# Decoder layer on eight cores: the causal mask as rows of the segment matmul, and the norm of y moved from VectorE to ScalarE

### What does this kernel compute?

```python
# mixer, for each prompt; chunks of 128 tokens, 16 heads of 64, 2 groups
acs = cumsum(dt * a)                                  # inside a chunk
seg = acs[..., :, None] - acs[..., None, :]
lmat = exp(where(causal, seg, -inf))                  # 128 x 128 for each head
y = (cb * lmat) @ (x * dt) + c @ state * exp(acs) + x * d_skip
y = y * silu(z)
y_ssm = group_rms_norm(y, ssm_norm_w, n_groups=2)     # y * rsqrt(mean(y^2) + 1e-5) * ssm_norm_w
y_conv = GroupRMSNorm(B * causal_dwconv3(C * h))
out = concat(y_conv, y_ssm) @ w_out
# then LayerNorm, the feed-forward part, LayerNorm
```

### What does the change do?

The mask matmul is taken out. The segment matmul gets 65 more rows (116 in all): 0 where the key comes no later than the query, and a large negative sum elsewhere, built from base-3 digits of the two positions. The multiplication of y by its norm factor goes from VectorE (`y_norm`, scalar-tensor) to ScalarE (`a_yn_of`, identity with a scale for each partition). The weight goes into the eight last 128-column blocks of each of the eight `w_out` tiles: one VectorE operation of 128x1024 for each tile (`scale_wo`), in the program behind the loop; `o_main` waits for it where it waited for the tile's load.

```diff
+STAIR_LO, STAIR_HI = -12, 63
+def stairs():
+    rows = []
+    unit = 1
+    while unit < 128:
+        for b in range(-(-128 // (3 * unit))):
+            a, r = np.zeros(128, np.float32), np.zeros(128, np.float32)
+            seen = set()
+            for i in range(3 * unit * b, min(3 * unit * (b + 1), 128)):
+                digit = (i // unit) % 3
+                seen.add(digit)
+                a[i] = (0.0, -2.0 ** STAIR_LO, -2.0 ** STAIR_HI)[digit]
+                r[i] = (2.0 ** STAIR_HI, 2.0 ** STAIR_LO, 0.0)[digit]
+            if len(seen) > 1:
+                rows.append((a, r))
+        unit *= 3
+    return rows
+NST = len(stairs())
+SEGK = 51 + NST
...
 def seg(c, q):
-                pe.matmul(pb[1], lhsT=segL[c % 2][0:51, :], rhs=segR[q // 2][0:51, (q % 2) * 512:(q % 2 + 1) * 512], start=True, stop=False)
-                pe.matmul(pb[1].rearrange("p (h s) -> p h s", s=128), lhsT=identb[:], rhs=bc(maskb[:].unsqueeze(1), [128, 4, 128]), start=False, stop=True).then_inc(p_sg, 1)
+                pe.matmul(pb[1], lhsT=segL[c % 2][0:SEGK, :], rhs=segR[q // 2][0:SEGK, (q % 2) * 512:(q % 2 + 1) * 512], start=True, stop=True).then_inc(p_sg, 1)
...
 def o_main(p, kd):
                 if p == 0:
-                    pe.wait_ge(d_f[3 + kd], 16)
+                    pe.wait_ge(v_wo, kd + 1)
...
+            def a_yn_of(n, g):
+                act.wait_ge(a_rs, 2 * n + 2)
+                A(yn[:, g * 512:(g + 1) * 512], tA[n % 2][:, g * 512:(g + 1) * 512], AF.Identity, scale=small[:, 2 + g:3 + g]).then_inc(a_yn, 1)
...
 (ScalarE's loop)
                 A(xTb[c % 2], pbb[0]).then_inc(a_xt, 1)
+                if c >= 2:
+                    a_yn_of(c - 2, 0)
                 a_exp_of(c, 2)
+                if c >= 2:
+                    a_yn_of(c - 2, 1)
                 a_cB_of(b)
...
-            def y_norm(n, g):
-                dve.wait_ge(a_rs, 2 * n + 2)
-                if n == 0:
-                    dve.wait_ge(d_late, 32)
-                else:
-                    dve.wait_ge(p_yT, n)
-                stt(half(yn, g), half(tA[n % 2], g), small[:, 2 + g:3 + g], half(snw, g), ALU.mult, ALU.mult).then_inc(v_yn, 1)
+            def scale_wo(kd):
+                dve.wait_ge(d_f[3 + kd], 16)
+                y_rows = wo[kd].rearrange("p (k c) -> p k c", c=128)[:, 8:16, :]
+                tt(y_rows, y_rows, bc(vecs[:, V_SNWCH:V_SNWCH + 8].unsqueeze(2), [128, 8, 128]), ALU.mult).then_inc(v_wo, 1)
...
 (VectorE's loop)
                 gb_of(a)
-                if c >= 2:
-                    y_norm(c - 2, 0)
                 pf_of(b)
-                if c >= 2:
-                    y_norm(c - 2, 1)
...
+            scale_wo(0)
             off_part(15, 0)
             conv_out(31)
             off_part(15, 1)
-            y_norm(14, 0)
-            y_norm(14, 1)
+            scale_wo(1)
             y_add(15, 0)
             s_add(15, 0)
+            scale_wo(2)
             y_add(15, 1)
             s_add(15, 1)
+            scale_wo(3)
...
-            y_norm(15, 0)
-            y_norm(15, 1)
+            scale_wo(4)
+            scale_wo(5)
...
 def res1(p, kd):
+                if g in (1, 2):
+                    scale_wo(5 + g)
...
+                        load(segR[g][51:SEGK, :].rearrange("p (h t) -> p h t", t=128), bc(cst_d[0:NST, C_MR:C_MR + 128].unsqueeze(1), [NST, 8, 128]), d_segc)
+                        load(segL[i][51:SEGK, :], cst_d[0:NST, C_ML:C_ML + 128], d_segc)
```

More of the change, by code:

```diff
@@ L18 @@
 RMS_EPS = 1e-5
-MASKED = -1e30
+STAIR_LO, STAIR_HI = -12, 63
 V_BADA, V_CW, V_CNW, V_SCW, V_SCB = 0, 48, 72, 80, 128
@@ L24 @@
 NV = 222
-C_ID, C_MLE, C_ONES, C_BONES, C_MASK, C_SEL = 0, 128, 256, 384, 512, 640
-NC_ = 656
+C_ID, C_MLE, C_ONES, C_BONES, C_SEL, C_ML, C_MR = 0, 128, 256, 384, 512, 528, 656
+NC_ = 784
+def stairs():
[16 more added lines that the diff above has]
+SEGK = 51 + NST
 def bc(ap, shape):
@@ L63, in build_program @@
     vecs_d = din("vecs", [128, NV])
-    snw_d = din("snw", [128, 1024])
     cst_d = din("consts", [128, NC_])
@@ L98, in build_program @@
         onesb = sb("onesb", [128, 128], BF16)
-        maskb = sb("maskb", [128, 128], BF16)
         selb = sb("selb", [128, NS], BF16)
@@ L144, in build_program @@
         d_wub = [sem(f"d_wub{i}") for i in range(3)]
-        d_vec, u_pl, pre0 = sem("d_vec"), sem("u_pl"), sem("pre0")
+        d_vec, u_pl = sem("d_vec"), sem("u_pl")
         d_w = [sem(f"d_w{i}") for i in range(5)]
@@ L166, in build_program @@
             sem(n) for n in ("a_gcs", "a_bt", "a_cbs", "a_cB", "a_exp", "a_rsc", "a_sqn", "a_rs", "a_xt", "a_sqc", "a_sbf", "a_ym"))
-        v_tA, v_pf, v_cA, v_mod, v_gb, v_yn, v_out, v_ya, v_sa, v_xw = (
-            sem(n) for n in ("v_tA", "v_pf", "v_cA", "v_mod", "v_gb", "v_yn", "v_out", "v_ya", "v_sa", "v_xw"))
+        v_tA, v_pf, v_cA, v_mod, v_gb, a_yn, v_out, v_ya, v_sa, v_xw, v_wo = (
+            sem(n) for n in ("v_tA", "v_pf", "v_cA", "v_mod", "v_gb", "a_yn", "v_out", "v_ya", "v_sa", "v_xw", "v_wo"))
         l_g, l_m, l_dec, l_ncp = (sem(n) for n in ("l_g", "l_m", "l_dec", "l_ncp"))
@@ L196, in build_program @@
         csb3 = r3(csb[:, :], 48)
-        cstage = wf(16400, 272)
+        cstage = wf(16400, 144)
         cTf = r3(wf(16912, 136), 17)
@@ L382, in pe_program @@
                     pe.wait_ge(v_cs, 12)
-                    pe.wait_ge(c_act, 6)
+                    pe.wait_ge(c_act, 5)
                     pe.wait_ge(v_dt, 2)
@@ L441, in po @@
                 if g == 0:
-                    pe.wait_ge(*((a_sbf, m) if m else (v_zero, 4)))
+                    pe.wait_ge(*((a_sbf, m) if m else (v_zero, 6)))
                     if m:
@@ L502, in seg @@
                     if c == 0:
-                        pe.wait_ge(d_segc, 64)
+                        pe.wait_ge(d_segc, 128)
                 if q % 2 == 0:
                     pe.wait_ge(d_sR[q // 2], 16 * (c + 1))
-                pe.matmul(pb[1], lhsT=segL[c % 2][0:51, :], rhs=segR[q // 2][0:51, (q % 2) * 512:(q % 2 + 1) * 512], start=True, stop=False)
-                pe.matmul(pb[1].rearrange("p (h s) -> p h s", s=128), lhsT=identb[:], rhs=bc(maskb[:].unsqueeze(1), [128, 4, 128]), start=False, stop=True).then_inc(p_sg, 1)
+                pe.matmul(pb[1], lhsT=segL[c % 2][0:SEGK, :], rhs=segR[q // 2][0:SEGK, (q % 2) * 512:(q % 2 + 1) * 512], start=True, stop=True).then_inc(p_sg, 1)
             def xT(c):
@@ L519, in yT @@
             def yT(n):
-                pe.wait_ge(v_yn, 2 * n + 2)
+                pe.wait_ge(a_yn, 2 * n + 2)
                 pe.wait_ge(*((a_xt, n + 3) if n <= 13 else (a_ym, n)))
@@ L726, in act_program @@
             A(bonesb[:], cstage[:, 0:128]).then_inc(c_act, 1)
-            A(maskb[:], cstage[:, 128:256]).then_inc(c_act, 1)
-            A(selb[:], cstage[:, 256:272]).then_inc(c_act, 1)
+            A(selb[:], cstage[:, 128:144]).then_inc(c_act, 1)
             A(onesb[:], ones).then_inc(c_act, 1)
@@ L758, in tap0 @@
                 elif u in (2, 3):
-                    act.wait_ge(pre0, 2)
+                    act.wait_ge(v_zero, 4)
                 if u >= 2:
@@ L910, in a_rs_of @@
                 if n >= 1:
-                    act.wait_ge(v_yn, 2 * n)
+                    act.wait_ge(a_yn, 2 * n)
                 A(small[:, 2:4], small[:, 0:2], AF.Ln, scale=1.0 / 512, bias=RMS_EPS).then_inc(a_rs, 1)
@@ L965, in act_program @@
             a_rs_of(14)
+            a_yn_of(14, 0)
+            a_yn_of(14, 1)
             a_ym_of(14)
@@ L971, in act_program @@
             a_rs_of(15)
+            a_yn_of(15, 0)
+            a_yn_of(15, 1)
             a_ym_of(15)
@@ L1124, in dve_program @@
             for i in (4, 5):
-                dve.memset(pre[i][:, 0:3], 0.0).then_inc(pre0, 1)
+                dve.memset(pre[i][:, 0:3], 0.0).then_inc(v_zero, 1)
             u_tile(1)
@@ L1170, in dve_program @@
                     dve.wait_ge(a_dt, 6)
-                    dve.wait_ge(c_act, 8)
+                    dve.wait_ge(c_act, 7)
                     stt(dt_b, dt_a, 0.0, dt_b, ALU.max, ALU.add).then_inc(v_dt, 1)
@@ L1234, in off_part @@
                 dve.wait_ge(p_po, 2 * m + g + 1)
+                if m >= 2:
+                    dve.wait_ge(a_yn, 2 * m - 3 + g)
                 if m == 0:
@@ L1300, in dve_program @@
                 if c == 0:
-                    dve.wait_ge(v_zero, 5)
+                    dve.wait_ge(v_zero, 7)
                 pf_of(a)
@@ L1350, in dve_program @@
             dve.wait_ge(l_m, 64)
-            dve.wait_ge(d_late, 32)
+            dve.wait_ge(d_late, 16)
             tt(pss, sg, sh, ALU.mult).then_inc(v_smp, 1)
@@ L1484, in dve_program @@
                     dve.wait_ge(v_smp, 18)
-                    tt(YSv[:, :, T:NTOK], zs0, bc(vecs[:, V_SNWCH:V_SNWCH + 8].unsqueeze(2), [128, 8, NS]), ALU.mult).then_inc(v_smp, 1)
+                    ts(YSv[:, :, T:NTOK], zs0, 1.0).then_inc(v_smp, 1)
                 if 3 <= j < 11:
@@ L1616, in decay @@
             def decay(m):
```

(14 more changed lines are left out.)

### What did one profiled run look like?

How to read it: one execution, slowest core, us unless ns; L and a number is a source line. 1 busy time by engine, 2 the same in 40 slices (tenths; PEclk the granted TensorE clock), 3 DMA queues, 4 the chain that set the end, 5 groups by cost and what they waited for, 6 DMA issues and landing times.

```text
span 1110.4 us, 21222 instructions; the slowest of 8 cores (1103.4 to 1110.4 us)
## 1 busy us (share of the span) xinstructions
PE 1032.1 (93%) x6728; PEld 536.0 (48%) x6728; DVE 693.5 (62%) x1225; ACT 498.9 (45%) x851; POOL 478.0 (43%) x428
## 2 busy tenths in 40 slices
PE   1389999999999999989999999999999999999993
PEld 1134444444554545534444456555555555554561
DVE  0176956578888888864899664454445444445674
ACT  1175877667777777741433552013101310123454
POOL 2151211057776767754367640444444440012432
PEclk9998999999999999989999999999999999999996
DMA  9995443436555754368872184466565532200113
GB/s 147 243 223 93 126 111 97 112 78 108 110 103 120 143 93 83 78 153 252 224 224 71 20 136 91 99 115 131 118 128 119 123 87 39 39 4 1 77 77 151
DMA packets 94106, 126.23 MB, mean 114 GB/s; under 512 B 9952, under 2 KB 71520, under 8 KB 92336
## 3 DMA queue, kind: packets, MB, share of 16 engines
q0 software_dynamic: 18288, 49.52, 27.3%
q1 hardware_dynamic: 75712, 75.37, 23.6%
HBM read 143.62 MB, written 31.03 MB: 157 GB/s over the span
## 4 chain that ended last, share of the span: by engine, by line
PE 81%; DMA 6%; issue 4%; DVE 4%; ACT 3%; POOL 1%; ACTq 0%; DVEq 0%; SPq 0%; POOLq 0%
PE PS L36 73%; DVE s_W L1097 3%; DMA s_RG<-w_xbc 2%; PE PS L507 2%; PE PS L506 2%; DMA s_YS<-x 2%; DMA s_RG<-w_ada 2%; ACT s_W L720 1%; PE PS L681 1%; PE PS L461 1%; ACT s_U L720 1%; PE PS L458 1%; PE PS L516 1%; DMA s_RG<-w_out 1%; PE PS L523 1%
## 5 line engine op out<-in xcount | busy, mean ns | idle before, releaser
L36 PE MATMUL PS<-s_U,s_RG 128*128 128x512 bf16 (+1 forms) x1424 | 272.7, 338 | 5.8 <-DVE s_U L1094 3.3
L720 ACT ACTIVATE s_W<-PS 128x512 f32<-128x512 f32 (+5 forms) x288 | 165.3, 613 | 168.0 <-PE PS L36 124.1
L1538 POOL TENSOR_TENSOR s_W<-s_W 128x512 bf16<-128x512 f32 (+2 forms) x112 | 164.4, 1486 | 103.5 <-ACT s_W L720 93.0
L36 PE MATMUL PS<-s_YC,s_U 128*128 128x512 bf16 (+3 forms) x911 | 190.9, 346 | 4.0 <-ACT s_W L720 4.0
L1097 DVE SCALAR_TENSOR_TENSOR s_W<-PS,s_mod,s_W 128x512 f32<-128x512 f32 (+3 forms) x192 | 124.9, 659 | 110.2 <-PE PS L36 101.0
L1097 DVE SCALAR_TENSOR_TENSOR s_W<-s_W,s_vecs 128x1024 f32<-128x1024 f32 (+1 forms) x136 | 147.5, 1088 | 51.3 <-ACT s_W L720 42.4
L36 PEld LDWEIGHTS PS<-s_U,s_RG 128*128 128x128 bf16 x1424 | 115.5, 98 | 128.5 <-issue 10.2
L36 PE MATMUL PS<-s_YS,s_U 128*128 128x512 bf16 (+3 forms) x872 | 154.3, 332 | 1.9 <-DVE s_YS L1089 1.9
L720 ACT ACTIVATE s_BC<-PS 128x512 f32<-128x512 f32 (+3 forms) x81 | 41.3, 510 | 228.9 <-PE PS L36 223.7
L36 PE MATMUL PS<-s_YS,s_RG 128*128 128x512 bf16 (+3 forms) x792 | 139.0, 332 | 0.0
L1089 DVE TENSOR_TENSOR s_W<-PS,s_W 128x512 f32<-128x512 f32 (+1 forms) x161 | 103.5, 683 | 41.8 <-PE PS L36 34.9
(11 more groups left out here) (190 smaller groups left out, 1153.9 us busy)
## 6 DMA issues: line engine op xcount, KB each, us to landing
s_RG<-w_ada POOLq DMA_DIRECT2D x24, 512.0 KB, 10.3
s_W<-x SPq DMA_DIRECT2D x5, 2048.0 KB, 13.8
zd<-s_W SPq DMA_DIRECT2D x32, 256.0 KB, 2.3
s_W<-zd SPq DMA_DIRECT2D x32, 256.0 KB, 6.3
s_RG<-w_cv POOLq DMA_DIRECT2D x24, 256.0 KB, 10.3
s_YS<-sts SPq DMA_DIRECT2D x12, 512.0 KB, 6.2
yT<-s_W SPq DMA_DIRECT2D x3, 2048.0 KB, 6.3
s_RG<-sts SPq DMA_DIRECT2D x11, 512.0 KB, 7.6
```

The lines of the kernel that those rows point to most:

```text
L36: last = pe.matmul(out, lhsT=l, rhs=m, start=(i == 0), stop=(i == len(pairs) - 1))
L720: A = lambda out, in_, func=AF.Copy, **kw: act.activation(out=out, in_=in_, func=func, **kw)
L1538: return pool.tensor_tensor(out=out, in0=in0, in1=in1, op=op)
```

### What were the times without the change?

| | before |
|---|---|
| median of 3 runs | 1113.38 us (1113.24 to 1113.87) |
| profiled execution | 1112.03 us, span 1110.4 us (core 3) |
| spans of the cores | 1103.4 to 1110.4 us |
| granted TensorE clock, mean | 0.982 of full speed on core 3 |
| PE matmul busy | 1032.1 us, 93% |
| DVE busy | 693.5 us, 62% |
| ACT busy | 498.9 us, 45% |
| POOL busy | 478.0 us, 43% |

### What did the forecast say?

The prediction took TensorE to set the loop's pace, with ScalarE taking back part of the 27 us saving. From 1113.4 us it took 19 off for the loop and added 7 behind it: 1101 us, range 1091 to 1109.

### Did it help?

Change in run time: +0.9%.

The changed kernel takes 1123.84 us (median of 4 runs, 1122.47 to 1124.21), the kernel before 1113.53 us beside it: a ratio of 1.009, 95% interval 1.0073 to 1.0108. It is 10.3 us slower. The profiled execution took 1122.47 us, with a span of 1120.9 us on core 1.

A forecast was written before the change was run, and what follows sets the result against it.

The forecast's parts named there:

- The saving on TensorE: In the loop: one 116-row matmul for two saves about 0.42 us a segment step, 1.7 a chunk, 27 us in all.
- ScalarE takes part of it back: In the loop: two more ScalarE operations of some 0.7 us a chunk; 15.4 us a chunk expected, 19 us saved.
- VectorE, 1.5 us a chunk lighter, doesn't bind: In the loop: VectorE, 1.5 us a chunk lighter, would not set the pace.
- The cost behind the loop: Behind the loop: output projection waits for VectorE's scalings, additions and a lower clock; 7 us lost.
- The sum: Whole kernel: 1113.4 us, less 19 in the loop, plus 7 behind it, gives 1101 us.
- a loss: Whole kernel: slower than before by over 0.2%, given a chance of 0.08.

### Why was the prediction wrong?

Two of VectorE's operations matter here. xw is the product of x and its decay, 128x1024 with both operands in SBUF, the last operation of each chunk. A scaling multiplies one w_out tile by the norm's weight, also 128x1024 from SBUF; a unit of the output projection waits for the scaling of its tile.

The main cause of the 10.3 us: the eight scalings cost some 20 us behind the loop (with them left out the kernel took 1103.5 us, with them 1123.8 us), and the loop, which should have paid for that, gave 11 us and not 26, because xw stood behind runs of GpSimd for 5.68 us in place of 1.22 us in five chunks. With GpSimd's gate (y times silu(z)) cut to 16 of 512 columns and the rest left as it was the loop fell from 254.2 to 239.7 us, xw took 1.22 us, and the kernel took 1100.9 us (ratio to the kernel before 0.9913), while the same cut in the kernel before showed no gain (ratio 0.9993, 0.9981 to 1.0005).

- **The saving on TensorE, put at 0.42 us for each segment step and 27 us in all: right.** The 116-row matmul takes 0.22 us from start to next start, its weights are loaded 0.21 us ahead of it, and the loop with TensorE near full is 25.5 us shorter (265.2 to 239.7 us).
- **"ScalarE takes part of it back, 15.4 us a chunk, 19 us saved": the wrong limit, and a sum that starts from the wrong chunk.** With short gates ScalarE was busy 58.8 of 66 us and TensorE still 65.8; with the mask matmul put back and the norm left on ScalarE the loop kept its 265.2 us. So ScalarE's two operations fitted. I had also taken a chunk of the kernel before as 16.6 us, where the chunks last 16.65 and 17.26 us in turn, 16.96 in the mean: 15.4 us a chunk would have saved 25 us, not 19. That the forecast of 19 us stood nearer to the measured 11 us is luck.
- **"VectorE, 1.5 us a chunk lighter, doesn't bind": the step that failed in the loop.** I read VectorE's load from the busy share and took its operations as of fixed length. At the old pace xw started 0.26 us ahead of GpSimd's run (chunk 14) and took 1.22 us; at the new pace it comes, in every other chunk from 2 to 10, in the middle of a run of five, and lasts until the run is over. Five delays of 4.5 us made five chunks 2.7 to 3.0 us longer, 14 us together. The sign of it was in the trace before: the norm's operations of VectorE took 0.73 us in half of the cases and 1.23 to 1.52 us in the others, and GpSimd's 128x1024 operation took 2.7 to 2.9 us in most chunks where it took 1.9 us in others.
- **The cost behind the loop, put at 7 us: the other step that failed, by a factor of three.** The mechanism was named rightly in the main (the first unit stands behind VectorE's last operation, tiles 2 and 3 behind additions that wait for TensorE), but not the collision, and the size was wrong. From the last segment matmul to the first unit went 11.7 us in place of 1.4 us: VectorE ended its loop 4.0 us after TensorE, and the first scaling took 6.37 us, not 1.2, beside GpSimd's last run. With that run held back until the scaling was done, it took 1.22 us and the way was 7.6 us. Units 1 to 3 then waited 2.98, 3.35 and 2.90 us where I had some 1.2, 2 and 2. The old wait of 3.6 us for the second tile's load is gone, as I had counted, but the four new waits make 19.7 us, and the granted clock was 0.70 in the 17 us behind the loop where it had been 0.80.
- **The sum.** Forecast -19 + 7 = -12 us; measured -11 in the loop, +10.3 from there to the first unit and about +11 from there to the seventh.

The Trainium skill, on its page "SBUF — State Buffer", section "Who interferes with whom", says that a VectorE instruction with two SBUF inputs contends with a GpSimd instruction that reads SBUF, and that one with at most one SBUF input, outside the 2-port perf modes, does not. The traces agree: xw, with both operands in SBUF, took 1.22 to 5.68 us, and VectorE's 151 two-tensor operations of 128x512 in the loop with one operand in PSUM took 0.67 to 0.69 us in every kernel. Had I applied this to xw and to the scalings, which I priced at the 1.2 us of an undisturbed xw, I would have given a loss a far larger chance.

Each part was tried alone. With the mask rows alone the kernel was slower than before (ratio 1.0059, 1.0043 to 1.0075; loop 273.2 us): VectorE, with the norm still on it, was busy 58.9 of 60 us, and TensorE waited 21.1 us for it in the loop. With the gate cut there too the loop fell by 8 us, to 265.3 us, and VectorE stayed as busy; that the rest is collisions with GpSimd's other operations is likely but not shown. The norm and the scalings alone left the loop as it was and paid in full behind it (ratio 1.0176, 1.015 to 1.0202). Only together do the two parts shorten the loop, and the scalings take back more than that.

### What carries over to other kernels?

When the engine that sets the pace gets faster, the others' work shifts against each other. Before counting on the gain, look for VectorE operations with both operands in SBUF near GpSimd runs, and compare the shortest and the longest duration of one kind of operation over several kernels: a spread such as 1.22 to 2.9 us may be waiting, which the busy share counts as work. And folding a factor into weights is free only where it stands off the path: eight operations of 1.2 us, 10 us in all, cost 20 us, because the first four were put between the last work of a loop and the units that need them, and the first of them ran into GpSimd's run. When testing for a collision, shorten the work that collides and leave the order alone, since an added wait brings a limit of its own; then see in the trace that nothing else had been waiting for the work you shortened.

### What did the runs show that I had not expected?

- A VectorE operation that is held up can lose to a whole run: xw took 5.68 us, through four operations of GpSimd that followed each other, not only through the one under way when it started.
- The first scaling of a w_out tile started at 473.49 us, 0.9 us before GpSimd's run at 474.40 us, and still ended 1.1 us after that run. GpSimd was issuing DMAs at that moment; but with the run held back the same scaling also overlapped such issues (from 478.51 us, beside issues from 476.80 to 479.44 us) and took 1.22 us. Why it lost though it had started first stays open.
- A 51-row matmul's weights were not loaded ahead (its load started with it, 0.42 us after the last load had ended), and neither were those of the 128-row mask matmul behind it, whose start came 0.32 us after its own. Those of the 116-row one were, 0.21 us ahead, and the next start came after 0.22 us.
